# Sparse attention with queries turned by DMA, running maxima three units further ahead, and outputs read one head later on the last products

### Which function is being tuned?

```python
q = rope(rms_norm(q.reshape(B, S, 16, 96), g_q), pos, 24)
s_c = einsum('btghd,bngd->bghtn', q, k_cmp) * scale      # compressed keys
o_c = masked_softmax(s_c, cmp_end <= t) @ v_cmp
s_s = einsum('btghd,bgtkd->bghtk', q, k_selected) * scale
o_s = masked_softmax(s_s, key_tok <= t) @ v_selected
s_w = einsum('btghd,bkgd->bghtk', q, k_window) * scale
o_w = masked_softmax(s_w, window_mask) @ v_window
o = gate0 * o_c + gate1 * o_s + gate2 * o_w
return (o * silu(z)) @ w_out
```

### Which lines change?

- Queries: ScalarE and VectorE make the f16 high and low parts from SBUF, padded to 128 columns by zeros that GpSimd writes; one transposing DMA of SyncE's queue per head turns both, up to three heads ahead, into a ring of four. `turn_q` leaves TensorE.
- Rough scores and maxima run one and a half heads ahead instead of one. The maxima of a head are turned in the middle of the head before it (`turn_max(n + 1)` ahead of `scores(n, 5)`), those of head 0 in the last tile of the input projection.
- Compressed scores of head n + 1 are made at the end of head n, in three products of 32 columns into the same columns, so that VectorE reads them in one operation instead of two.
- `values(n - 1, 3)` is made in one piece ahead of `beside(4)`, and VectorE reads head n - 1 at the end of head n (before: head n - 2 at the beginning of head n), its last tile first. TensorE waits for that tile ahead of the compressed values.
- ScalarE's `max_row` moves from ahead of unit 0 to between units 3 and 4.

```diff
...
+                    QR, QS = 4, 3
+                    qT = [at_slab(f"qT{a}", 112 + 2 * a, [P, 2, SEQ], F16) for a in range(QR)]
+                    qT_hi = lambda n: qT[n % QR][0:DK + 2, 0, :]
+                    qT_lo = lambda n: qT[n % QR][0:DK, 1, :]
+                    q16 = [at_slab(f"q16_{a}", 128 + 2 * a, [P, 2, NT, P], F16) for a in range(QS)]
+                    q_head = lambda n: qs[:, :, n * DK:(n + 1) * DK]
...
+                    def turn_q(sp, n):
+                        if n == 0:
+                            sp.wait_ge(rows_set, 2)
+                        sp.wait_ge(q_lo, n + 1)
+                        if n:
+                            sp.wait_ge(q_landed, 16 * n)
+                        if n >= QR:
+                            sp.wait_ge(s_done, U * (n - QR + 1))
+                        sp.dma_start_transpose(qT[n % QR][:, :, :].rearrange("d s (t c) -> d (s t) c", t=NT),
+                                               q16[n % QS][:, :, :, :].rearrange("p s t d -> p (s t d)")
+                                               ).then_inc(q_landed, 16)
                     def sync(sp):
+                        for n in range(2, H):
+                            turn_q(sp, n)
...
+                            if n == 0 and u == 0:
                                 pe.wait_ge(kt_hi, 2 * G + 1)
                                 pe.wait_ge(kt_lo, 2 * G + 1)
-                            if n % HPG == 0:
-                                pe.wait_ge(normed1, KCMP + 1 + NT * (n // HPG + 1))
-                            for t in range(NT):
-                                last = nc.tensor.transpose(x_bank[0:DK, t * P:(t + 1) * P],
-                                                           qs[:, t, n * DK:(n + 1) * DK], ident[:, :])
-                            last.then_inc(q_turned, 1)
-                        def first_scores(n, u):
-                            a, k = n % 2, U * n + u
-                            i, branches = tile_of[u]
-                            tok, keys = slice(i * P, (i + 1) * P), (i + 1) * P
                             if u == 0:
-                                pe.wait_ge(q_hi, n + 1)
+                                pe.wait_ge(q_landed, 16 * (n + 1))
                             if k >= 2:
                                 pe.wait_ge(max_done, k - 1)
+                            if n >= 2 and u == 1:
+                                pe.wait_ge(m_in, n)
+                            if n == 1 and u < 2:
+                                pe.wait_ge(n_left, NT * (NIN - 1) + u + 1)
...
                                 large_term(n, u, 0, u)
                                 mask(n, u)
-                                if u == 0 and n + 1 < H:
-                                    turn_q(n + 1)
...
-                            a = n % 2
-                            pe.wait_ge(q_lo, n + 1)
                             for i in range(NT):
                                 tok = slice(i * P, (i + 1) * P)
-                                dst = x_bank[:, i * 2 * NC:(i + 1) * 2 * NC]
-                                nc.tensor.matmul(dst, qT_hi[a][0:DK, tok], kcT[:, :, n // HPG, :], start=True, stop=False)
-                                last = nc.tensor.matmul(dst[:, 0:NC], qT_lo[a][:, tok], kcT[:, 0, n // HPG, :],
-                                                        start=False, stop=True)
+                                dst = x_bank[:, i * NC:(i + 1) * NC]
+                                nc.tensor.matmul(dst, qT_hi(n)[0:DK, tok], kcT[:, 0, n // HPG, :], start=True, stop=False)
+                                nc.tensor.matmul(dst, qT_hi(n)[0:DK, tok], kcT[:, 1, n // HPG, :], start=False, stop=False)
+                                last = nc.tensor.matmul(dst, qT_lo(n)[:, tok], kcT[:, 0, n // HPG, :], start=False, stop=True)
                             last.then_inc(c_done, 1)
...
                             pe.wait_ge(sub_done, U * n + (2, 4, 5, 6)[i])
                             if n and i == 0:
-                                pe.wait_ge(o_left, 2 * n - 1)
-                            if n and i == NT - 1:
                                 pe.wait_ge(o_left, 2 * n)
...
                         def ahead(u):
                             first_scores(0, u)
                             first_scores(0, u + 1)
+                            if u + 2 == U:
+                                compressed_scores(0)
+                        def beside_last(k):
+                            if k == KP - 1:
+                                turn_max(0)
+                            elif k:
+                                first_scores(1, k - 1)
                         def attend():
                             for n in range(H):
-                                more = n + 1 < H
-                                def beside(u):
-                                    if more:
-                                        first_scores(n + 1, u)
-                                    else:
-                                        turn_o(u)
-                                compressed_scores(n)
-                                turn_max(n)
+                                def beside(j):
+                                    ahead_n, u = n + 1 + (j + HALF_U) // U, (j + HALF_U) % U
+                                    if n + 1 == H:
+                                        turn_o(j)
+                                    elif ahead_n < H:
+                                        first_scores(ahead_n, u)
                                 start_scores(n)
+                                if n == 0:
+                                    first_scores(1, 2)
+                                    pe.wait_ge(r1_made, HALF_GATE)
                                 scores(n, 2)
                                 mask(n, 2)
                                 if n:
...
                                 beside(1)
                                 if n:
                                     values(n - 1, 1)
+                                beside(2)
+                                if n:
                                     values(n - 1, 2)
                                 scores(n, 4)
                                 mask(n, 4)
-                                beside(2)
                                 beside(3)
+                                if n + 1 < H:
+                                    turn_max(n + 1)
                                 scores(n, 5)
                                 mask(n, 5)
                                 turn_compressed(n)
+                                if n:
+                                    values(n - 1, 3)
                                 beside(4)
+                                pe.wait_ge(ct_ready, n + 1)
+                                if n + 1 < H:
+                                    compressed_scores(n + 1)
                                 if n:
-                                    values(n - 1, 3, (0,))
+                                    pe.wait_ge(o_left, 2 * n - 1)
+                                compressed_values(n)
                                 beside(5)
-                                if n:
-                                    values(n - 1, 3, (1,))
-                                compressed_values(n)
                             out_products()
...
                         def high(n):
-                            act.wait_ge(q_turned, n + 1)
-                            nc.scalar.activation(qT_hi[n % 2][0:DK, :], x_bank[0:DK, :], ACT.Copy).then_inc(q_hi, 1)
+                            if n % HPG == 0:
+                                act.wait_ge(normed1, KCMP + 1 + NT * (n // HPG + 1))
+                            if n >= QS:
+                                act.wait_ge(q_landed, 16 * (n - QS + 1))
+                            nc.scalar.activation(q16[n % QS][:, 0, :, 0:DK], q_head(n), ACT.Copy).then_inc(q_hi, 1)
...
+                            high(2)
+                            max_row(0)
                             for n in range(H):
-                                max_row(n)
                                 if n == 0:
                                     act.wait_ge(gain_step, GAIN_STEPS)
                                     act.wait_ge(v_step, V_REST)
+                                exponential(n, 0)
+                                if n + QS < H:
+                                    high(n + QS)
+                                exponential(n, 1)
                                 if n % 2 and n < 2 * KP:
...
                                 exponential(n, 3)
+                                if n + 1 < H:
+                                    max_row(n + 1)
                                 exponential(n, 4)
                                 exponential(n, 5)
...
+                    def q_low(dve, n):
+                        dve.wait_ge(q_hi, n + 1)
+                        at = q16[n % QS]
+                        nc.vector.tensor_tensor(at[:, 1, :, 0:DK], q_head(n), at[:, 0, :, 0:DK],
```

(131 more changed lines are left out.)

9 lines of the change are left out of this document (1 added, 8 removed).

### What did one profiled run look like?

One profiled execution on the slowest core, in us unless ns is written; L12 is line 12 of the kernel. 1 busy time (PEld: TensorE's weight loads), 2 busy tenths in 40 slices (PEclk: granted clock), 3 DMA queues, 4 the chain that ended last, 5 costly groups with the idle time before them and its releaser, 6 DMA issues.

```text
span 853.6 us, 16381 instructions
## 1 busy us (share of the span) xinstructions
PE 827.9 (97%) x5785; PEld 686.6 (80%) x5785; DVE 552.8 (65%) x1544; ACT 493.1 (58%) x1183; POOL 484.2 (57%) x628
## 2 busy tenths in 40 slices
PE   6999998999999997999999999999999999999998
PEld 6999998888888885788888887778887677777786
DVE  4899988887887788461111113476789688888521
ACT  5446658887887886531334223444344889988620
POOL 2000315878887876344446343565674799999641
PEclk9999999899999999999999999999999999999999
DMA  6423232646456545242247222123312100100011
GB/s 220 134 88 96 80 115 82 132 118 117 94 126 118 124 83 130 69 141 78 74 119 156 94 65 82 51 99 105 98 51 99 50 2 3 51 2 3 2 50 49
DMA packets 100763, 73.60 MB, mean 86 GB/s; under 512 B 70197, under 2 KB 83786, under 8 KB 100682
## 3 DMA queue, kind: packets, MB, share of 16 engines
q1 hardware_dynamic: 100640, 72.55, 31.6%
q10 hardware_dynamic: 42, 0.01, 0.0%
HBM read 55.63 MB, written 2.10 MB: 68 GB/s over the span
## 4 chain that ended last, share of the span: by engine, by line
PE 79%; DVE 9%; ACT 5%; issue 3%; DMA 2%; SPq 1%; POOL 1%; ACTq 0%; DVEq 0%; POOLq 0%
PE bank L97 18%; PE bank L99 18%; PE bank L98 18%; PE bank L1286 3%; DVE w_lo L2198 2%; PE bank L510 2%; PE bank L492 2%; PE bank L519 2%; PE bank L511 2%; PE bank L1269 1%; DMA qkT<-k 1%; PE bank L599 1%; ACT prob L1678 1%; PE bank L600 1%; PE bank L598 1%
## 5 line engine op out<-in xcount | busy, mean ns | idle before, releaser
L2018 POOL TENSOR_TENSOR w_lo<-w_raw,w_hi 128x2048 fp32r<-128x2048 f32 (+1 forms) x26 | 118.4, 4554 | 124.2 <-ACT w_hi L1741 124.1
L97 PE MATMUL bank<-w_hi,h_hi 128*128 128x512 f32 (+3 forms) x472 | 171.4, 363 | 2.0 <-DVE h_lo L2118 1.0
L99 PE MATMUL bank<-w_hi,h_lo 128*128 128x512 f32 (+3 forms) x472 | 166.8, 353 | 0.0
L98 PE MATMUL bank<-w_lo,h_hi 128*128 128x512 f32 (+3 forms) x472 | 166.8, 353 | 0.0
L1741 ACT ACTIVATE w_hi<-w_raw 128x2048 fp32r<-128x2048 f32 (+1 forms) x26 | 49.2, 1892 | 94.0 <-PE bank L99 94.0
L97 PEld LDWEIGHTS bank<-w_hi,h_hi 128*128 128x128 f32 x472 | 88.8, 188 | 15.3 <-issue 3.7
L99 PEld LDWEIGHTS bank<-w_hi,h_lo 128*128 128x128 f32 x472 | 88.7, 188 | 11.5
L98 PEld LDWEIGHTS bank<-w_lo,h_hi 128*128 128x128 f32 x472 | 88.9, 188 | 10.1
L797 POOL TENSOR_TENSOR p<-kvr,p 128x512 f16<-128x512 f32 (+1 forms) x96 | 88.5, 942 | 10.3 <-ACT p L713 9.9
L97 PE MATMUL bank<-w_hi,c_hi 128*128 128x256 f32 (+1 forms) x224 | 78.6, 351 | 0.3 <-DVE w_lo L2277 0.2
L97 PE MATMUL bank<-w_hi,o_hi 128*128 128x512 f32 x192 | 77.7, 405 | 0.4 <-DVE o_lo L2354 0.4
(11 more groups left out here) (362 smaller groups left out, 2336.7 us busy)
## 6 DMA issues: line engine op xcount, KB each, us to landing
w_raw<-in_nsa_w_in SPq DMA_DIRECT2D x10, 1024.0 KB, 5.0
w_raw<-in_mla_w_in SPq DMA_DIRECT2D x8, 1024.0 KB, 5.1
w_raw<-in_mla_w_out SPq DMA_DIRECT2D x8, 1024.0 KB, 5.1
w_raw<-in_nsa_w_in SPq DMA_DIRECT2D x8, 984.0 KB, 5.0
w_raw<-in_nsa_w_out SPq DMA_DIRECT2D x4, 1024.0 KB, 5.1
w_raw<-in_mla_w_uq SPq DMA_DIRECT2D x7, 576.0 KB, 4.5
w_raw<-in_mla_w_ukv SPq DMA_DIRECT2D x15, 256.0 KB, 2.9
w_raw<-in_mla_w_in SPq DMA_DIRECT2D x4, 704.0 KB, 5.7
```

Of the source, the lines that this page charges most:

```text
L97: nc.tensor.matmul(out, a[0], b[0], start=start, stop=False)
L98: nc.tensor.matmul(out, a[0], b[1], start=False, stop=False)
L99: return nc.tensor.matmul(out, a[1], b[0], start=False, stop=stop)
L2018: nc.gpsimd.tensor_tensor(w_lo[g % 2][:, :, 0:width], w_raw[g % 2][:, :, 0:width], w_hi[g % 2][:, :, 0:width].bitcast(F32), ALU.subtract). ...
```

### How fast was the old version?

| | |
|---|---|
| time, median of 3 | 854.93 us (854.12 to 855.47) |
| profiled execution: time, span | 855.4 us, 853.6 us |
| mean granted TensorE clock | 0.994 of full speed |
| busy share of the span: TensorE, weight loads, VectorE, ScalarE, GpSimd | 97%, 80%, 65%, 58%, 57% |
| share of the chain that ended last: TensorE, VectorE, ScalarE | 79%, 9%, 5% |
| sparse attention in the trace | about 664 to 804 us |
| in 680 to 780 us, TensorE busy in each 20 us | 20.00 us |
| all waits of TensorE for other engines from 640 to 800 us | 1.0 us for ScalarE's exponentials, 0.5 us for VectorE at the first scores of head 0, 0.3 us for row maxima |

### What did the forecast say?

The prediction took TensorE to set the pace at 8.41 us a head, with GpSimd hardly freer. Heads of about 8.25 us save 2.5 us, the start 1.0: 854.9 - 2.5 - 1.0 = 851.4 us, range 846.5 to 857.0.

### Did it help?

The kernel now needs 2.3% more time.

The kernel with the change takes 873.99 us (median of 4, 872.12 to 876.66), beside 854.62 us for the kernel before: ratio 1.023 (95% interval 1.0216 to 1.0244), 19.4 us slower.

What follows compares the result with a forecast made beforehand.

Steps and rivals of the forecast that it cites:

- Four transposes less on TensorE, and four narrow products more, give 0.33 us a head: Sparse attention, per head: 0.43 us of query transposes leave TensorE, about 0.1 us of products added; alone 5.3 us saved.
- TensorE's wait for VectorE's reading of the last tile costs 0.2 us a head: At a head's end TensorE, with about 0.55 us of filler work, waits about 0.2 us for VectorE's 0.59 us read.
- The loop from TensorE over VectorE's reading and maxima to the turned maxima is 8.2 to 8.4 us: Turned maxima hang on VectorE reaching unit 5 after reading all outputs: 8.2 to 8.4 us; head about 8.25 us.
- The prediction's own strongest way to the other side: Loop over VectorE longer than TensorE's work, 8.7 us a head, time about 858.5 us; chance of slower 0.25.
- GpSimd can fall behind in the heads with low weights and catch up: GpSimd's work unchanged, 19.64 of 20 us busy: low-weight heads gain less, falling a few units behind, catching up later.
- The start gains 1 us: At the start, TensorE's 0.5 us wait for VectorE goes and head 0's maxima turn inside the projection: 1 us less.

### Why was the prediction wrong?

The change made the kernel 19.4 us slower (873.99 us against 854.62, ratio 1.023), where 3.5 us less were forecast. The main cause is the order of the work: the change ties a head into one serial chain TensorE, VectorE, TensorE, ScalarE, TensorE, VectorE, TensorE, in which the engines wait in turn, and a head takes 9.61 us instead of 8.41. Two edits that only reorder the changed kernel show it. With VectorE's low queries taken from between two maxima, to a place where they also run shorter, it took 866.0 us; with the compressed values moved as well, from behind VectorE's reading of the last tile into TensorE's wait for the first exponentials, 856.2 us (ratio 1.0033 to the kernel before). The queries came by DMA in both.

- **Four transposes less on TensorE, and four narrow products more, give 0.33 us a head.** This step failed. TensorE's timeline was without a break, and the prediction took that for TensorE setting the pace. But the transposes stood where TensorE would have waited for ScalarE. From the mask of unit 0 to the scores of unit 3 it is 1.57 us in the kernel before and 1.58 us after the change: that is two exponentials of unit 0 with their handing over. With half of the transposes left out of the kernel before, it took 855.06 us against 854.73 (ratio 0.9993 to 1.0012), and from mask to scores it was again 1.58 us. So the 0.43 us of transposes turned into a pause of 0.51 us in the changed kernel.
- **TensorE's wait for VectorE's reading of the last tile costs 0.2 us a head.** Right place, mis-sized: the pause is 0.41 us. VectorE's three operations end 0.92 us after the last values product starts (725.67 to 726.59), and TensorE had 0.5 us of other work.
- **The loop from TensorE over VectorE's reading and maxima to the turned maxima is 8.2 to 8.4 us.** This is the step that decided, and it failed twice: the head that it was to give took 9.61 us. The estimate rested on what VectorE has less to do, and named no idle time. In fact VectorE stood idle for about 1 us in each head (0.98 in the one shown), until the first product of unit 3 came, which waits behind ScalarE's exponentials; the loop passes through them as well. And the low queries, which the prediction took to become cheaper than their 0.68 us, took 1.07 us, between the maxima of units 4 and 5. Moving them alone, which also made them shorter, gave back 8 us. The prediction's own strongest way to the other side named this loop, at 8.7 us a head; the measured head is 9.61.
- **GpSimd can fall behind in the heads with low weights and catch up.** It did not come to that in the changed kernel: GpSimd was busy in 85 of 100 us, before in 94. With the low queries and the compressed values both moved it did: three heads, each right behind one with low weights, took 9.19 us instead of 8.2.
- **The start gains 1 us.** It did not. The wait of TensorE for VectorE at the start became 1.0 us instead of 0.5, and from 481 us, ahead of everything that the change brings, to the first exponentials of head 0 it is 0.4 us more.

A wait can't be removed by itself in such a ring. With the compressed values put ahead of the last products, TensorE no longer waited for the reading, but the changed kernel took 878.2 us, and 872.3 us with the low queries later as well: TensorE now waited for ScalarE's copy of the turned maxima and for VectorE's later maxima.

Two timelines point to why the low queries cost more than before. VectorE and GpSimd in one stretch of the changed kernel:

```profile
730.94 0.56 DVE L877 CUSTOM_DVE_ANT_0 scored<-bank,band 128x384 f32<-128x384 f32 x1 [0.98 <-PE bank L504]
...
731.60 1.09 POOL L825 TENSOR_TENSOR p<-kvr,p 128x512 f16<-128x512 f32 x1 [0.27 <-ACT p L738]
...
732.03 1.07 DVE L863 TENSOR_TENSOR q<-qs,q 128x384 f16<-128x384 f32 x1
732.64 0.96 POOL L838 TENSOR_TENSOR kvr<-kvr,o_sw 128x256 f32<-128x256 f32 x1
```

The low queries begin while GpSimd is in its subtraction, and end 0.4 us after it; GpSimd's next operation, 0.64 us elsewhere, then takes 0.96 us. Put behind the maxima of the next head's unit 0, the same operation took 0.57 us, and the GpSimd operation that began within it took 0.83:

```profile
736.15 0.57 DVE L863 TENSOR_TENSOR q<-qs,q 128x384 f16<-128x384 f32 x1
...
736.39 0.83 POOL L841 TENSOR_TENSOR z<-kvr,z 128x256 f32<-128x256 f32 x1
```

Before the change it read one input from PSUM and took 675 to 687 ns in all sixteen heads. The Trainium skill, "SBUF — State Buffer", section "Who interferes with whom", states that a VectorE instruction with two SBUF inputs contends with a GpSimd instruction that reads SBUF, and one with at most one SBUF input outside the two-port modes does not. The traces agree: 675 to 687 ns with one input from SBUF, 546 to 2803 ns with two. That this contention is the cause is read from the timelines; no run changed it by itself.

### To carry to other kernels

An engine without a break in the profile need not set the pace: ask, for each piece that is to leave it, what the next instruction would wait for, and whether that ends any earlier. When work is moved among engines that hand a head to each other, add up the loop through all of them, idle times included, and not the work of the busiest. Put independent work where a wait can't be avoided, here the compressed values into the exponentials' 1.6 us, and keep side work such as the low queries out of the stretch between two hand-overs.

### What did the runs show of the hardware?

Making the low queries from SBUF instead of PSUM took VectorE from 0.68 us for 96 rows of 512 columns to a median of 1.07 us for 128 rows of 384, at a place where GpSimd was at work on SBUF, and 0.57 us at a place where it met another GpSimd operation (which then took 0.83 instead of 0.64 us). ScalarE's copies of the same queries took 0.51 to 0.52 us throughout.
